# Routing on one core: GpSimd forms the gather's remainders, counts in bfloat16, and a shorter wait before expert 0

## The edit

The remainders move from VectorE (one operation per tile, the second behind the first `pick`) to GpSimd (a multiplication into a scratch tile, then a subtraction), right behind its two powers. The matrix `chosen` and the ones and triangle that count it become bfloat16; GpSimd converts the constants once at the start. The first half of expert 0's gate and up waits for three VectorE and two ScalarE evictions, and the second half for all eight. Several semaphores are merged, and a branch of `ada_fin` that no block takes is removed.

```diff
-        sel = const[:, C_SEL:C_SEL + P]
+        count_w = const[:, C_COUNT:C_COUNT + P].bitcast(BF16)
...
+        lo_sum = HT[:, 2048:3072]
...
+        chosen = t2(rt(8, 32).bitcast(BF16))
+        tri_b, ones_b = count_w[:, 0:P], count_w[:, P:2 * P]
...
+            pool.wait_ge(const_in, 32)
+            nc.gpsimd.tensor_copy(count_w, const[:, C_TRI:C_TRI + 2 * P]).then_inc(pool_consts, 1)
...
+            def low_parts(L):
+
+                pool.wait_ge(rt_mm, 2 * L.l + 1)
+                for t in range(NT):
+                    pool.wait_ge(pow_done, 13 + 4 * L.l + t)
+                    if t:
+                        pool.wait_ge(lo_ready, 2 * L.l + t)
+                    nc.gpsimd.tensor_scalar(lo_sum.rearrange("p (k q) -> p k q", k=KC), x_cols[t], msn[:, t:t + 1], None, ALU.mult
+                                            ).then_inc(lo_raw, 1)
+                    pool.wait_ge(lo_raw, 2 * L.l + t + 1)
+                    pool.wait_ge(xn_ready, 4 * L.l + t + 1)
+                    nc.gpsimd.tensor_tensor(xlo[:, t, :], lo_sum, xhi[:, t, :], ALU.subtract).then_inc(lo_ready, 1)
+
             for t in range(NT):
                 inverse_root(12 + t, msn[:, t:t + 1])
+            low_parts(layers[0])
             windows(layers[0])
...
-                chosen = t2(rt(8))
-                mm(PS[:, 3, 0:32], ones, chosen[:, 0, :], start=True, stop=False)
-                mm(PS[:, 3, 0:32], ones, chosen[:, 1, :], start=False, stop=True).then_inc(rt_cnt, 1)
-                mm(PS[:, 2, 0:32], ones, chosen[:, 1, :], start=True, stop=False)
-                mm(PS[:, 2, 0:32], tri, chosen[:, 0, :], start=False, stop=True)
-                mm(PS[:, 2, 32:64], tri, chosen[:, 1, :], start=True, stop=True).then_inc(rt_cnt, 1)
+                pe.wait_ge(pool_consts, 2)
+                mm(PS[:, 3, 0:32], ones_b, chosen[:, 0, :], start=True, stop=False)
+                mm(PS[:, 3, 0:32], ones_b, chosen[:, 1, :], start=False, stop=True).then_inc(rt_cnt, 1)
+                mm(PS[:, 2, 0:32], ones_b, chosen[:, 1, :], start=True, stop=False)
+                mm(PS[:, 2, 0:32], tri_b, chosen[:, 0, :], start=False, stop=True)
+                mm(PS[:, 2, 32:64], tri_b, chosen[:, 1, :], start=True, stop=True).then_inc(rt_cnt, 1)
                 stay_busy(2, 7)
...
                 pe.wait_ge(L.gu_in[L.slot(0)], 32)
+                pe.wait_ge(L.xs_v, 3)
+                pe.wait_ge(L.xs_a, 2)
+                gate_up(L.slot(0), dense, range(4)).then_inc(L.gu_half, 1)
+                pe.wait_ge(L.gu2_in[L.slot(0)], 32)
                 pe.wait_ge(L.xs_v, 4)
                 pe.wait_ge(L.xs_a, 4)
-                gate_up(L.slot(0), dense, range(4)).then_inc(L.gu_half, 1)
-                pe.wait_ge(L.gu2_in[L.slot(0)], 32)
                 gate_up(L.slot(0), dense, range(4, KC)).then_inc(L.gu_done, 1)
...
-            def low_parts(L, t):
-
-                dve.wait_ge(xn_ready, 4 * L.l + t + 1)
-                V.scalar_tensor_tensor(xlo[:, t, :].rearrange("p (k q) -> p k q", k=KC), x_cols[t], msn[:, t:t + 1],
-                                       xhi[:, t, :].rearrange("p (k q) -> p k q", k=KC), ALU.mult, ALU.subtract).then_inc(lo_ready, 1)
...
                 mean_square(n, 1)
-                low_parts(L, 0)
...
                 pick(L, dpos)
-                low_parts(L, 1)
```

More of the change, by code:

```diff
@@ L36 @@
 UP = SEQ + 2 * PAD
-C_ID, C_TRI, C_ONES, C_SEL = 0, 128, 256, 384
+C_ID, C_TRI, C_ONES, C_COUNT = 0, 128, 256, 384
 C_IOTA = 512
@@ L71, in constants @@
     c[:, C_ONES:C_ONES + P] = 1
-    c[::32, C_SEL:C_SEL + P] = 1
     c[:, C_IOTA:C_IOTA + HALF] = np.arange(HALF)
@@ L269, in program @@
         chain = sem("chain")
-        zeroed, minus_half, silu_c, lam_sum, lam_exp = (sem(n) for n in ("zeroed", "minus_half", "silu_c", "lam_sum", "lam_exp"))
+        zeroed, pool_consts, silu_c, lam_exp = (sem(n) for n in ("zeroed", "pool_consts", "silu_c", "lam_exp"))
         ss_ready, ms_ready, pow_done, xn0_ready = (sem(n) for n in ("ss_ready", "ms_ready", "pow_done", "xn0_ready"))
         mod_mm, mod_raw, mod_fin, mod_used, ada_acc = (sem(n) for n in ("mod_mm", "mod_raw", "mod_fin", "mod_used", "ada_acc"))
-        xt_x, xt_c, h_x, h_c = (sem(n) for n in ("xt_x", "xt_c", "h_x", "h_c"))
+        xt, h_x, h_c = (sem(n) for n in ("xt", "h_x", "h_c"))
         proj_done, proj_used, sq_ready, qn_ready, kq_tr, kq_in = (sem(n) for n in ("proj_done", "proj_used", "sq_ready", "qn_ready", "kq_tr", "kq_in"))
@@ L276, in program @@
             sem(n) for n in ("scored", "max_ready", "exp_done", "w_ready", "w_tr", "wT_ready", "pv_done", "o_ready", "on_ready", "o_tr", "oT_ready"))
-        op_done, x_upd, ssn_ready, xn_ready, nt_tr, h2_v, h2_a, lo_ready = (sem(n) for n in ("op_done", "x_upd", "ssn_ready", "xn_ready", "nt_tr", "h2_v", "h2_a", "lo_ready"))
+        op_done, x_upd, ssn_ready, xn_ready, nt_tr, h2_v, h2_a, lo_raw, lo_ready = (sem(n) for n in ("op_done", "x_upd", "ssn_ready", "xn_ready", "nt_tr", "h2_v", "h2_a", "lo_raw", "lo_ready"))
         xr_tr, xr_v, xr_a, rb_mm, rw_ready = (sem(n) for n in ("xr_tr", "xr_v", "xr_a", "rb_mm", "rw_ready"))
-        rt_part, rt_sb, rt_logit, lg_ready, lg_exp, rt_sel, rt_cnt, routed = (sem(n) for n in ("rt_part", "rt_sb", "rt_logit", "lg_ready", "lg_exp", "rt_sel", "rt_cnt", "routed"))
+        rt_mm, rt_sb, lg_ready, lg_exp, rt_sel, rt_cnt, routed = (sem(n) for n in ("rt_mm", "rt_sb", "lg_ready", "lg_exp", "rt_sel", "rt_cnt", "routed"))
         pin_in, pout_in, invn_in, u_done, up_ready, d_ready, y1_done, y1_ready, po_done = (
             sem(n) for n in ("pin_in", "pout_in", "invn_in", "u_done", "up_ready", "d_ready", "y1_done", "y1_ready", "po_done"))
-        diag_in, spread_in, spread_mm, spread_used = (sem(n) for n in ("diag_in", "spread_in", "spread_mm", "spread_used"))
+        spread_in, spread_mm, spread_used = (sem(n) for n in ("spread_in", "spread_mm", "spread_used"))
         out_stored, borders = sem("out_stored"), sem("borders")
@@ L435, in _ @@
         def _(pool):
-            nc.gpsimd.memset(mhalf[:, :], -0.5).then_inc(minus_half, 1)
-            pool.wait_ge(minus_half, 1)
+            nc.gpsimd.memset(mhalf[:, :], -0.5).then_inc(pool_consts, 1)
+            pool.wait_ge(pool_consts, 1)
+            pool.wait_ge(const_in, 32)
+            nc.gpsimd.tensor_copy(count_w, const[:, C_TRI:C_TRI + 2 * P]).then_inc(pool_consts, 1)
             def inverse_root(n, ap):
@@ L492, in _ @@
                 inverse_root(16 + t, msn[:, t:t + 1])
+            low_parts(layers[1])
             windows(layers[1])
@@ L526, in ada_fin @@
                         pe.wait_ge(mod_raw, 2 * n + (2 if i % 6 in SPREAD_PARTS else half + 1))
[L527 to L531, removed]
+                        for k in range(4 * half, 4 * half + 4):
+                            ins = tr(PS[:, half, 128 * (k % 4):128 * (k % 4) + 128], by_column(i, modraw, k), ident)
                 else:
@@ L553, in fin_product @@
                     ins.then_inc(mod_fin, 1)
-            pe.wait_ge(const_in, 16)
+            pe.wait_ge(const_in, 32)
             pe.wait_ge(spread_in, 1)
@@ L587, in _ @@
                     ins = tr(PS[:, 4 + k % 2, P * t:P * t + P], xn0[:, t, P * k:P * k + P], ident)
-                ins.then_inc(xt_x, 1)
+                ins.then_inc(xt, 1)
             first_blocks(0)
@@ L612, in _ @@
                     ins = tr(PS[:, 2 + k % 2, P * t:P * t + P], ctx_sb[:, t, P * k:P * k + P], ident)
-                ins.then_inc(xt_c, 1)
+                ins.then_inc(xt, 1)
             first_keys(1)
@@ L781, in route_products @@
                                  start=c == 0, stop=c == 1)
-                ins.then_inc(rt_part, 1)
+                ins.then_inc(rt_mm, 1)
                 pe.wait_ge(rt_sb, L.l + 1)
@@ L786, in route_products @@
                              const[:, C_STACK:C_STACK + 32], start=True, stop=True)
-                ins.then_inc(rt_logit, 1)
+                ins.then_inc(rt_mm, 1)
                 stay_busy(5, 7)
@@ L998, in _ @@
             act.dma_start(const[:, :], const_d[:, 0:N_CONST]).then_inc(const_in, 16)
-            act.dma_start(diag, const_d[:, C_DIAG:C_DIAG + 16]).then_inc(diag_in, 16)
+            act.dma_start(diag, const_d[:, C_DIAG:C_DIAG + 16]).then_inc(const_in, 16)
             act.dma_start(rows, row_d[0].partition_broadcast(P)).then_inc(rows_in, 16)
@@ L1037, in _ @@
             for k in range(KC):
-                act.wait_ge(xt_c, k + 1)
+                act.wait_ge(xt, KC + k + 1)
                 A(hT[:, k, 256:512], PS[:, 2 + k % 2, 0:256], ACT.Identity, bias=col(2, 1)[:, k:k + 1],
                   scale=col(2, 0)[:, k:k + 1]).then_inc(h_c, 1)
-            act.wait_ge(lam_sum, 1)
             A(lam_s, lam_s, ACT.Exp).then_inc(lam_exp, 1)
@@ L1160, in route_part @@
                 square_tokens(n, 1)
-                act.wait_ge(rt_part, L.l + 1)
+                act.wait_ge(rt_mm, 2 * L.l + 1)
```

(10 more changed lines are left out.)

## The program it belongs to

```python
def moe(h_flat, router_w, router_b, w_gate, w_up, w_down):
    n, d = h_flat.shape
    experts, gates = route(h_flat, router_w, router_b)   # top 2 within the best of 4 groups
    ...                                                  # sort the pairs (token, expert) by expert
    def expert_block(args):
        xb, e = args
        return (jax.nn.silu(xb @ w_gate[e]) * (xb @ w_up[e])) @ w_down[e]
    ys = lax.map(expert_block, (xs, block_e)).reshape(n_slots, d)
    ys = ys * slot_gate[:, None].astype(ys.dtype)
    return jax.ops.segment_sum(ys, slot_tok, num_segments=n + 1)[:n]

def reference(x, c, ctx, ...):
    for i in range(DEPTH):                               # DEPTH = 2
        ...
        x = x + g1 * y                                   # y: attention or pooling
        h2 = modulate(rms_norm(x, norm2_g[i]), sh2, s2)
        out = moe(h2.reshape(-1, D), router_w, router_b, w_gate[i], w_up[i], w_down[i])
        x = x + g2 * out.reshape(B, L, D)
    return x
```

## Baseline

| | before |
|---|---|
| median of 3 runs | 1315.17 us (1313.86 to 1315.86) |
| profiled execution | 1319.76 us, span 1318.0 us |
| granted TensorE clock, mean | 0.978 |
| PE busy | 1209.4 us (92%) |
| DVE busy | 455.7 us (35%) |
| POOL busy | 73.2 us (6%) |
| HBM over the span | 368 GB/s |

### Profiler output for the unedited kernel

One profiled execution on the slowest core, in us unless ns is written; L12 is line 12 of the kernel. 1 busy time (PEld: TensorE's weight loads), 2 busy tenths in 40 slices (PEclk: granted clock), 3 DMA queues, 4 the chain that ended last, 5 costly groups with the idle time before them and its releaser, 6 DMA issues.

```text
span 1318.0 us, 13674 instructions
## 1 busy us (share of the span) xinstructions
PE 1209.4 (92%) x5018; PEld 496.0 (38%) x5018; DVE 455.7 (35%) x915; ACT 177.6 (13%) x375; POOL 73.2 (6%) x86
## 2 busy tenths in 40 slices
PE   6999999889999999898988999899999998888988
PEld 3444445544333333332322376443333332222322
DVE  4296676576122212121211135652221221211112
ACT  2211226522000000000000011310000000000000
POOL 0013100000000000000000000000000000000000
PEclk8999999999999999998999999999999999989989
DMA  9948759286999999999999994679999999999995
GB/s 352 383 183 348 262 209 400 94 352 252 405 423 421 422 421 422 422 422 422 422 422 422 414 410 188 269 308 408 422 422 422 422 422 422 421 422 422 422 422 216
DMA packets 80932, 485.50 MB, mean 368 GB/s; under 512 B 6146, under 2 KB 7682, under 8 KB 31748
## 3 DMA queue, kind: packets, MB, share of 16 engines
q1 hardware_dynamic: 79168, 481.91, 89.6%
q10 hardware_dynamic: 1732, 3.16, 0.7%
HBM read 484.00 MB, written 1.05 MB: 368 GB/s over the span
## 4 chain that ended last, share of the span: by engine, by line
PE 62%; DMA 14%; SPq 13%; DVE 4%; issue 3%; ACT 2%; POOL 0%; DVEq 0%; ACTq 0%
PE PS L821 21%; DMA ring<-in_moe_w_up 13%; PE PS L840 11%; SPq L319 10%; PE PS L629 8%; PE PS L849 6%; SPq L324 3%; PE PS L599 2%; PE PS L966 2%; PE PS L986 2%; PE PS L701 2%; DMA ring<-in_attn_w_in 2%; PE PS L831 1%; DVE KQH L1760 1%; PE PS L749 1%
## 5 line engine op out<-in xcount | busy, mean ns | idle before, releaser
L821 PE MATMUL PS<-ring,KQH 128*64 128x512 f32 x2048 | 482.0, 615 | 33.3 <-DMA ring<-in_moe_w_up 31.8
L821 PEld LDWEIGHTS PS<-ring,KQH 128*64 128x64 f32 x2048 | 146.4, 141 | 314.7 <-issue 277.6
L840 PE MATMUL PS<-ring,KQH 128*64 128x512 f32 x1024 | 230.8, 592 | 2.3 <-ACT KQH L1181 1.4
L840 PEld LDWEIGHTS PS<-ring,KQH 128*64 128x64 f32 x1024 | 73.0, 137 | 148.3 <-issue 145.1
L1742 DVE TENSOR_TENSOR TMP<-PS,TMP 64x512 f32<-64x512 f32 x64 | 44.1, 688 | 230.8 <-PE PS L840 229.8
L1742 DVE TENSOR_TENSOR TMP<-PS,KQH 64x512 f32<-64x512 f32 x64 | 44.1, 689 | 230.4 <-PE PS L840 229.3
L849 PE MATMUL PS<-TMP,KQH 128*128 128x512 f32 x256 | 118.4, 605 | 1.6 <-DVE TMP L1742 1.6
L1195 ACT ACTIVATE KQH<-PS 128x256 f32<-128x256 f32 x62 | 23.8, 383 | 670.1 <-PE PS L821 650.6
L629 PE MATMUL PS<-ring,KQH 128*128 128x512 f32 x256 | 114.0, 593 | 0.0
L1760 DVE TENSOR_TENSOR KQH<-KQH,PS 128x256 f32<-128x256 f32 x64 | 38.7, 605 | 157.2 <-ACT KQH L1195 157.2
L459 POOL COPY KQH<-KQH 128x512 f32 x62 | 38.0, 614 | 826.2 <-PE PS L821 765.9
(11 more groups left out here) (242 smaller groups left out, 791.7 us busy)
## 6 DMA issues: line engine op xcount, KB each, us to landing
ring<-in_moe_w_gate SPq DMA_DIRECT2D x128, 1024.0 KB, 26.6
ring<-in_moe_w_up SPq DMA_DIRECT2D x128, 1024.0 KB, 26.7
ring<-in_moe_w_down SPq DMA_DIRECT2D x64, 2048.0 KB, 27.6
ring<-in_ada_w SPq DMA_DIRECT2D x23, 2048.0 KB, 13.2
ring<-in_attn_w_in SPq DMA_DIRECT2D x2, 4096.0 KB, 12.8
ring<-in_attn_w_in SPq DMA_DIRECT2D x2, 2048.0 KB, 21.0
ring<-in_attn_w_out SPq DMA_DIRECT2D x1, 4096.0 KB, 24.1
ring<-in_pool_w_in SPq DMA_DIRECT2D x1, 4096.0 KB, 24.9
```

The costliest lines, as they stand in the source:

```text
L821: ins = mm(PS[64 * f:64 * f + 64, 4, :], xs[:, k, 0:SLOTS], gu_w[s][:, :, k, 256 * f:256 * f + 256], start=k == 0, stop=k == KC - 1)
L840: ins = mm(PS[64 * f:64 * f + 64, 6, :], lhs, dn_w[s][:, c, 512 * f:512 * f + 512], start=c == 0, stop=c == 3)
```

## Expected

The end was to move with expert 0's first gate-and-up half, since loads stop after routing. Gains of 2.1 us in layer 0 and 3.0 in layer 1, 5.1 us, less 0.6 for contention, gave 1310.7 us, range 1307.8 to 1314.2.

## On the chip

Run time stayed within half a per cent, up by 0.47%.

The changed kernel takes 1322.88 us (median of 4 runs, 1322.12 to 1323.93), against 1315.51 us for the kernel before in the same measurement. The ratio is 1.0047 with a 95% interval of 1.003 to 1.0065 (the two medians alone give 1.0056), so it is slower by 3.9 to 8.6 us. The profiled execution of the change took 1322.39 us, with a span of 1320.5 us. That of the kernel before was longer than its own median: TensorE's granted clock was 0.87 in its first 40 us, against 1.00 after, and it came to layer 0's routing 3.1 us later. From expert 0 of layer 1 to the end it took 460.1 us against 457.9 us after, which no run explains. For these two reasons the two spans differ by only 2.5 us; what follows compares stretches, not times since the start.

What follows compares the result with a forecast made beforehand.

Steps and rivals of the forecast that it cites:

- nothing loads between routing and expert 0: After routing the three weight buffers are full: 0 GB/s while the first expert waits for its tokens.
- 0.6 us in all for contention: Deduction from the summed gains for port contention with GpSimd's four passes over 128x1024: 0.6 us.
- Its sentence on the other side: GpSimd's passes slow VectorE's chain, or last remainder 3 us after picks in both layers: about 1318 us; slower: 0.08.
- four gains: Savings on the path to expert 0's first gate-and-up half: 2.1 us in layer 0, 3.0 in layer 1.
- the logits: Routing: with the remainder off VectorE, the logits' matmuls, not GpSimd's slowed power, end the wait; about 0.75 us per layer.
- the counts: Routing: bfloat16 counts remove VectorE's 0.37 us wait and a little ahead of the scan; about 0.45 us.
- the gather's products with the second remainder: Layer 1: low products no longer wait for the second remainder, 0.75 us plus some 0.2; layer 0: little.
- the shorter wait: Expert 0's first half starts behind the last gather product, not the last eviction; saves about 0.85 us.
- its half-speed filler: Layer 0: filler matmuls at half speed last until 299.13 us, so the remainder hides little there.
- the four passes: GpSimd's passes over 128x1024, estimated at 7 to 10 us from a 614 ns 128x512 copy; just fits before the picks.

## Afterwards

### Why the prediction was wrong

The prediction gave 1310.7 us (1307.8 to 1314.2) and a chance of 0.08 for slower; the change measured 1322.9 us, slower by a ratio of 1.0047.

**The main cause.** Moving the remainders to GpSimd put four passes over 128x1024 beside VectorE's chain of short dependent operations that picks the experts, and that chain went from 6.4 to 12.1 us in each layer. Beside a GpSimd pass that reads SBUF, a VectorE operation with two tensor inputs in SBUF was held: for 2.2 of the 2.35 us of a subtraction, and for the first half, 1.95 of 3.85 us, of a multiplication. Four operations per layer were caught: 1.96 and 2.03 us were lost beside the two subtractions, and 0.24 and 1.47 us beside the two multiplications, 5.7 us per layer. With the remainders alone moved, the kernel before took 1330.6 us against 1317.6 us beside it (ratio 1.0085); with everything but the move it took 1314.0 us (ratio 0.9981); with GpSimd writing zeros in place of reading, 1311.2 us (ratio 0.9946); with a copy of 1.04 us in place of the subtraction of 2.35, the chain took 9.4 us and the kernel 1318.0 us (ratio 1.0008). In the page SBUF — State Buffer, section "Who interferes with whom", the Trainium skill says that a VectorE instruction with two SBUF inputs contends with a GpSimd instruction that reads SBUF, and not with one that only writes it. This case's traces agree: a VectorE operation over 128x64 took 2.26 us beside GpSimd's subtraction and 0.23 us beside a fill with zeros.

**What bounds the kernel.** The prediction said that nothing loads between routing and expert 0, and that the end moves with the start of expert 0. That held in all kernels. The routing of the two layers together, up to expert 0, changed by +7.1 us in the change, by -2.8 us with the remainders back on VectorE, by +12.5 us with the remainders alone moved, by -6.4 us with zeros and by +0.2 us with the copy, and each of these lies within the interval of the measured time.

**The step that failed.** The prediction took off 0.6 us in all for contention between GpSimd's passes and VectorE's chain; the chain's stretching was 11.4 us over both layers. The 0.6 us were not worked out from any row. The prediction saw that GpSimd's power took 2.26 us beside VectorE's remainder and 0.55 us alone, counted this as time to be won, and did not turn it round: the engine that was held through VectorE's long operation of 2 us was GpSimd, and in the change the short operations of VectorE were held beside GpSimd's long ones. Its sentence on the other side named a slowed chain, but with 1318 us, some 3 us above the kernel before where 7.4 us were measured, and at a chance of 0.08.

**A second cost: the clock.** Because the chain was longer, TensorE stood idle for 6.07 us before the counts of each layer, and its granted clock behind them, 1.00 in layer 1 of the kernel before, was 0.50, the lower of 1.2 and 2.4 GHz. In layer 1 the four filler matmuls behind the counts, which keep TensorE busy, took 3.76 us instead of 1.96, and the step from the first pick to the gather's products with the second remainder took 3.70 us, against 2.07 us in the variant where GpSimd writes zeros. So 1.6 us of layer 1's loss are the clock's, and by the same comparison 0.5 us of layer 0's (2.52 against 2.06). The whole sum closes: 11.4 us of the chain and 2.1 us of the clock, less the 6.4 us of gains that the variant with zeros shows, are the 7.1 us. That the clock fell because of the longer idle time is likely, not shown: with the copy, TensorE was idle for 3.4 us in both layers, and the filler then took 3.63 us in layer 1 and 1.96 us in layer 0.

**The gains.** The prediction added up four gains, one of them for layer 1 alone. They came as forecast, or larger, in the variant where GpSimd writes zeros: the logits 0.8 us earlier per layer (0.75 predicted), the counts 0.6 us (0.45), the gather's products with the second remainder 0.9 us earlier behind the picks (0.95 in layer 1, little in layer 0), and expert 0 another 0.9 us earlier behind these by the shorter wait (0.85). The sum was 3.2 us in both layers, where 2.1 and 3.0 us were predicted. Layer 0 was undersized because the prediction took its half-speed filler, 3.58 us in the trace of before, for a property of the kernel; with the remainders on VectorE, or with zeros, the rest of the change left in, the same filler took 1.96 us and ended before the picks. Why that one execution was granted the lower clock there, behind 1.16 us of idle time, no run shows.

**GpSimd's time.** The prediction put the four passes at 7 to 10 us from the time of a 128x512 copy, so that they would just end before the first pick; they took 12.4 us (3.85 + 2.35 + 3.87 + 2.34). They still ended 2.9 us before the first pick in both layers, so this was not what cost the time. But the picks were late: less the 5.7 us of stretching, the first pick would have come some 2.8 us before the last pass ended, an estimate from these times. By this estimate the passes would not have fitted, as the second half of its sentence on the other side feared, and only the stretched chain hid it.

### What to carry to other kernels

Before moving work from VectorE to GpSimd to relieve VectorE, look at what VectorE does meanwhile: if it is a chain of dependent operations with two SBUF tensor inputs, each reading pass of GpSimd can stop the chain for half of the pass or nearly all of it, and a 0.2 us operation becomes a 2 us one. Put such passes beside operations like those that ran at their usual speed here (reductions of one input, and one whose second tensor input lies in PSUM), beside work of no critical chain, or leave the work where it was. When one engine's small operation is stretched beside the other's long one in the trace of before, expect the reverse too, and price it per collision, not as a share.

### What the runs showed of the hardware

How long a GpSimd pass holds VectorE off can be read from the end of the stretched operation, less its usual duration, less the start of the pass. It is not the whole pass:

| GpSimd pass over 128x1024 | duration | VectorE held off for |
|---|---|---|
| multiplication, strided input, float32 | 3.84 to 3.89 us | 1.94 to 1.96 us |
| subtraction, two inputs | 2.34 to 2.35 us | 2.19 to 2.20 us |
| copy with a change of type | 1.04 us | 0.88 to 0.89 us |
| fill with zeros | 0.95 us | not at all |

In the second half of the multiplication, operations with two SBUF inputs ran at their usual speed beside it (one over 128x64 took 0.23 us at 849.29 us in layer 1 of the changed kernel, while the multiplication ran from 846.65 to 850.52). The Trainium skill, in SBUF — State Buffer, section "SBUF: two separate sides", says that the pair of SBUF ports that VectorE and GpSimd share is held for the whole instruction; for the subtraction that is nearly so, for the strided multiplication the measurement is half of it, and the measurement decides. Whether the stride or the kind of operation makes the difference, no run shows.
